# Sums of squares token by token, and half of the convolution moved ahead of the cached values, in a hybrid attention layer

## The chip, the cores and the metric

The kernel runs on the 8 cores of one Trainium2 chip. The cores exchange nothing: each holds an eighth of the prompt's queries and one of the eight sample streams, and works out all keys and values of the prompt for itself. The metric is the device time of the slowest core in microseconds, median of several executions.

## The reference, cut to what matters

```python
def rmsnorm(x, g):
    y = x * rsqrt(mean(x * x, axis=-1) + EPS)      # a sum of squares per token
    return y * g

def layer(x, prev_k, prev_v, prev_logf, prev_pool, prev_conv, ...):
    h = rmsnorm(x, norm_g)                          # 1024 channels
    pu, pg, q, k, v, ag, fl, cb, cc, cx, cgate = split(h @ w_in)
    a = (pool_mixer(pu) @ pool_w) * pool_scale * silu(pg)
    q, k = rmsnorm(q) , rmsnorm(k)                  # per head of 64
    F = cumsum(concat(prev_logf, log_sigmoid(fl + b_f)))
    o = softmax(q K^T / 8 + F_q - F_k, causal) V    # 8 heads
    b = o * silu(ag)
    z = cc * cx
    c = cb * conv3(z) * silu(cgate)                 # causal, width 3
    return x + concat(a, b, c) @ w_out
```

The prompt has 2,048 tokens, the sample 8 streams of 16 tokens over 1,024 cached ones.

## The kernel before

**First half, keys and values.** Eight groups of 256 tokens (the first has the 16 sample tokens too). Every product is made of three TensorE matmuls in a 32-bit format with short mantissa, high by high, high by low and low by high (`three`, L1272 to L1274), so each operand is split: ScalarE writes the high part, VectorE the low part (`x_high`, `x_low`, `w_high`, `w_low`). A group is four key pairs (`keys_out` empties them) and four value units (six in the first group; `value_out` empties them and scales by the token's reciprocal root, r_x). The root needs the sum of squares over the 1,024 channels, which lie on the partitions: ScalarE squares x (`x_squares`), VectorE adds over the eight channel tiles (`x_sums`, `x_reduce`), TensorE adds over the partitions with a column of ones (`x_total`, L1320), VectorE and GpSimd take the root (`token_scales`, `rstd`). The core's own tokens with their halo (e_raw, 400 columns) go through the same a second time after the second group (L837, L1023, L1352). All loads go through SyncE's queue, in program order: the nine parts of the key and value weights each wait for the part two before (`load_w`), then `load_x(1)`, small tensors, e_raw, and the later `load_x`.

**Second half, by written-out orders.** `SP_STEPS`, `POOL_STEPS`, `ACT_STEPS`, `DVE_STEPS` and `PE_STEPS` list what each engine does, in order; every step waits by semaphores. The input projection of the own tokens goes in 24 slabs of 128 columns (`SLABS`; ck and cv are the cached keys and values and take slab places), each with 24 matmuls, a load into a ring of four buffers, a split on ScalarE and VectorE, and an emptying. `norm` spreads the roots of queries (0 to 3) and keys (4 to 7) and scales them on VectorE. `forget` and `cache_forget` make the cumulative log gates; the second is a scan over 1,040 columns on 8 partitions. `scores (p, b, half)` is one of eight fills of the scores of head pair p, which ScalarE empties (L925); the first pair has one pair of banks, so each of its fills waits for the emptying of the one before. Per pair there follow `block_max`, `maxima`, `turn`, `spread`, `shift` (subtract the maximum), `exp`, `outputs`, `sum`, `sums`, `inverse`, `sums_spread`, `rescale`, `mix`. `out_begun` starts the output slabs on all inputs but the last; slabs 24 to 31 end them.

Of the kernel before, what the change touches and what calls it, by code (L numbers as in the profile page):

```python
# [75 lines left out]
NOUT = D // P  # L76
Q0 = 2 * DP
# [27 lines left out]
    ("scores", (0, 3, 1)), ("split", 15), ("split", 16), ("scores", (1, 0, 0)), ("split", 17),
    ("scores", (1, 0, 1)), ("exp", (0, 0)), ("slab", 14), ("exp", (0, 1)), ("exp", (0, 2)), ("scores", (1, 1, 0)),
    ("scores", (1, 1, 1)), ("scores", (1, 2, 0)), ("split", 18), ("exp", (0, 3)), ("split", 19),
    ("scores", (1, 2, 1)), ("slab", 17), ("scores", (1, 3, 0)), ("scores", (1, 3, 1)), ("split", 20),
    ("scores", (2, 0, 0)), ("scores", (2, 0, 1)), ("scores", (2, 1, 0)), ("scores", (2, 1, 1)),
    ("scores", (2, 2, 0)), ("exp", (1, 0)), ("slab", 18), ("scores", (2, 2, 1)), ("split", 21), ("exp", (1, 1)),  # L110
    ("scores", (2, 3, 0)), ("exp", (1, 2)), ("exp", (1, 3)), ("scores", (2, 3, 1)), ("split", 22),
    ("scores", (3, 0, 0)), ("split", 23), ("scores", (3, 0, 1)), ("slab", 21), ("scores", (3, 1, 0)),
    ("scores", (3, 1, 1)), ("scores", (3, 2, 0)), ("exp", (2, 0)), ("scores", (3, 2, 1)), ("exp", (2, 1)),
    ("exp", (2, 2)), ("slab", 22), ("exp", (2, 3)), ("scores", (3, 3, 0)), ("scores", (3, 3, 1)), ("slab", 23),
    ("exp", (3, 0)), ("exp", (3, 1)), ("exp", (3, 2)), ("exp", (3, 3)),
# [3 lines left out]
    ("q_squares", 0), ("split", 2), ("split", 3), ("q_sums", 0), ("q_squares", 1), ("q_sums", 1), ("split", 4),  # L119
    ("new_k_squares", 0), ("q_squares", 2), ("q_squares", 3), ("q_sums", 2), ("norm", 0), ("q_sums", 3),  # L120
    ("split", 5), ("new_k_sums", 0), ("logits", 0), ("norm", 1), ("norm", 2), ("norm", 3), ("norm", 4), ("norm", 5),
    ("norm", 6), ("norm", 7), ("split", 8), ("cache_forget", 0), ("split", 9), ("forget", 0), ("split", 10),
    ("slab", 8), ("sample_scores", 0), ("block_max", (0, 0)), ("split", 11), ("slab", 9), ("slab", 10),
    ("block_max", (0, 1)), ("pool", 0), ("slab", 11), ("block_max", (0, 2)), ("split", 14), ("pool", 1),
    ("sample_out", 0), ("block_max", (0, 3)), ("maxima", (0,)), ("split", 15), ("turn", (0,)), ("split", 16),
    ("shift", (0, 0)), ("shift", (0, 1)), ("block_max", (1, 0)), ("shift", (0, 2)), ("shift", (0, 3)), ("slab", 15),
    ("split", 17), ("sum", (0, 0)), ("sum", (0, 1)), ("sum", (0, 2)), ("slab", 16), ("sum", (0, 3)),
    ("block_max", (1, 1)), ("conv", 0), ("block_max", (1, 2)), ("sums", (0,)), ("block_max", (1, 3)), ("slab", 17),
    ("maxima", (1,)), ("split", 18), ("inverse", (0,)), ("turn", (1,)), ("split", 19), ("block_max", (2, 0)),
    ("rescale", (0,)), ("shift", (1, 0)), ("mix", (0,)), ("shift", (1, 1)), ("block_max", (2, 1)), ("split", 20),  # L130
    ("shift", (1, 2)), ("block_max", (2, 2)), ("shift", (1, 3)), ("sum", (1, 0)), ("sum", (1, 1)), ("sum", (1, 2)),
    ("sum", (1, 3)), ("split", 21), ("sums", (1,)), ("slab", 19), ("slab", 20), ("block_max", (2, 3)),
    ("inverse", (1,)), ("maxima", (2,)), ("split", 22), ("slab", 21), ("turn", (2,)), ("split", 23),
    ("rescale", (1,)), ("shift", (2, 0)), ("mix", (1,)), ("shift", (2, 1)), ("shift", (2, 2)), ("shift", (2, 3)),
    ("sum", (2, 0)), ("sum", (2, 1)), ("sum", (2, 2)), ("sum", (2, 3)), ("sums", (2,)), ("conv", 1), ("slab", 22),
    ("inverse", (2,)), ("block_max", (3, 0)), ("rescale", (2,)), ("mix", (2,)), ("block_max", (3, 1)),
    ("block_max", (3, 2)), ("block_max", (3, 3)), ("maxima", (3,)), ("slab", 23), ("turn", (3,)), ("shift", (3, 0)),
# [6 lines left out]
    ("slab", 0), ("slab", 1), ("q_sums", 0), ("slab", 2), ("q_sums", 1), ("slab", 3), ("norm", 0), ("q_sums", 2),  # L144
    ("norm", 1), ("q_sums", 3), ("new_k_sums", 0), ("slab", 4), ("norm", 2), ("slab", 5), ("norm", 3), ("norm", 4),
    ("norm", 5), ("norm", 6), ("norm", 7), ("forget", 0), ("slab", 7), ("slab", 8), ("scores", (0, 0, 0)),
    ("sample_scores", 0), ("slab", 9), ("scores", (0, 0, 1)), ("slab", 10), ("scores", (0, 1, 0)), ("pool", 0),
    ("scores", (0, 1, 1)), ("sample_turn", 0), ("scores", (0, 2, 0)), ("slab", 11), ("scores", (0, 2, 1)),
    ("slab", 12), ("scores", (0, 3, 0)), ("slab", 13), ("scores", (0, 3, 1)), ("pool", 1), ("sample_out", 0),
    ("scores", (1, 0, 0)), ("turn", (0,)), ("scores", (1, 0, 1)), ("spread", (0,)), ("slab", 14), ("slab", 15),  # L150
    ("scores", (1, 1, 0)), ("scores", (1, 1, 1)), ("slab", 16), ("scores", (1, 2, 0)), ("outputs", (0, 0)),
    ("scores", (1, 2, 1)), ("scores", (1, 3, 0)), ("slab", 17), ("outputs", (0, 1)), ("scores", (1, 3, 1)),
    ("outputs", (0, 2)), ("outputs", (0, 3)), ("scores", (2, 0, 0)), ("scores", (2, 0, 1)), ("inverse", (0,)),
    ("turn", (1,)), ("sums_spread", (0,)), ("scores", (2, 1, 0)), ("spread", (1,)), ("scores", (2, 1, 1)),
    ("scores", (2, 2, 0)), ("slab", 18), ("scores", (2, 2, 1)), ("slab", 19), ("scores", (2, 3, 0)),
    ("scores", (2, 3, 1)), ("outputs", (1, 0)), ("outputs", (1, 1)), ("slab", 20), ("outputs", (1, 2)),
    ("scores", (3, 0, 0)), ("outputs", (1, 3)), ("scores", (3, 0, 1)), ("inverse", (1,)), ("slab", 21),
    ("scores", (3, 1, 0)), ("turn", (2,)), ("scores", (3, 1, 1)), ("sums_spread", (1,)), ("spread", (2,)),
    ("scores", (3, 2, 0)), ("slab", 22), ("scores", (3, 2, 1)), ("scores", (3, 3, 0)), ("outputs", (2, 0)),
    ("slab", 23), ("outputs", (2, 1)), ("outputs", (2, 2)), ("scores", (3, 3, 1)), ("outputs", (2, 3)),  # L160
    ("inverse", (2,)), ("sums_spread", (2,)), ("out_begun", 5), ("out_begun", 4), ("turn", (3,)), ("out_begun", 3),
    ("spread", (3,)), ("out_begun", 1), ("out_begun", 2), ("outputs", (3, 0)), ("outputs", (3, 1)),
# [1531 lines left out]
```

## Time and profile before

| what | value |
|---|---|
| median of 3 runs | 420.48 us (419.22 to 420.81) |
| profiled execution, its own time | 419.45 us |
| its span, slowest core (core 1) | 417.9 us |
| spans of the eight cores | 410.7 to 417.9 us |
| TensorE busy, core 1 | 392.5 us, 94% of the span |
| VectorE, ScalarE, GpSimd busy | 219.5, 194.1, 66.2 us |
| bytes moved by DMA | 37.72 MB, mean 90 GB/s |

The profiled execution is core 1's. Its time exceeds its span by 1.55 us, which lie before the first and after the last instruction. A busy TensorE is not one at its peak: matmuls overlap and their ends are modelled, so the length of a step is read from start to start.

### The profile page before, as it was taken

The numbers are of one execution on the slowest core, as the hardware profiler recorded it, in microseconds if no ns is written. First come the engines' busy times: TensorE is split into PE (matmuls) and PEld (weight loads), VectorE is DVE, ScalarE is ACT, GpSimd is POOL, SyncE is SP. The second block draws the span as 40 slices with busy tenths as digits, with TensorE's granted clock in tenths as the row PEclk, the third lists the DMA queues.
The fourth block names the chain that finished last, engine by engine and source line by source line (L and its number), as shares of the span: only waits on it lengthen the run. The fifth ranks groups of instructions, "written<-read, shape, count | busy, mean of one in ns | idle before, by whom it ended". The sixth has DMA issues, their size and how long they took to land.

```text
span 417.9 us, 9148 instructions; the slowest of 8 cores (410.7 to 417.9 us)
## 1 busy us (share of the span) xinstructions
PE 392.5 (94%) x3355; PEld 359.5 (86%) x3355; DVE 219.5 (53%) x422; ACT 194.1 (46%) x411; POOL 66.2 (16%) x85
## 2 busy tenths in 40 slices
PE   0798989999999999999999999898799999999997
PEld 0798889999999999999999988486598898887885
DVE  2565553507337260613402534845698998976743
ACT  4666236153175533416125212366887895760400
POOL 1001020230300302030303643870000000000000
PEclk9988999999999999999999969889999999998999
DMA  6684030300303021030032633346432109524003
GB/s 145 214 258 160 0 102 2 100 2 3 103 0 102 2 61 41 2 103 0 2 105 98 237 118 102 82 176 204 152 103 62 43 28 234 99 92 169 2 0 108
DMA packets 19659, 37.72 MB, mean 90 GB/s; under 512 B 4472, under 2 KB 13336, under 8 KB 18720
## 3 DMA queue, kind: packets, MB, share of 16 engines
q1 hardware_dynamic: 19616, 37.14, 28.7%
q8 instruction: 28, 0.46, 0.4%
q14 instruction: 15, 0.12, 0.1%
HBM read 34.86 MB, written 2.27 MB: 89 GB/s over the span
## 4 chain that ended last, share of the span: by engine, by line
PE 89%; DMA 4%; ACT 2%; issue 2%; DVE 2%; SPq 0%; DVEq 0%; ACTq 0%
PE banks L1272 22%; PE banks L1274 20%; PE banks L1273 20%; PE banks L1572 7%; PE banks L1509 6%; PE banks L1561 4%; DMA wk_raw<-wk 2%; DMA x_raw<-xg 1%; ACT t L925 1%; PE banks L1312 1%; PE banks L1448 1%; PE banks L1331 1%; PE banks L1537 1%; PE banks L1371 1%; PE banks L1545 1%
## 5 line engine op out<-in xcount | busy, mean ns | idle before, releaser
L1272 PE MATMUL banks<-x_hi,wk_hi 128*128 128x256 f32 (+1 forms) x256 | 75.0, 293 | 13.7 <-DVE wk_lo L982 9.8
L1272 PE MATMUL banks<-wv_hi,x_hi 128*128 128x260 f32 (+1 forms) x272 | 78.3, 288 | 1.5 <-DVE wv_lo L982 1.5
L1273 PE MATMUL banks<-wv_lo,x_hi 128*128 128x260 f32 (+1 forms) x272 | 77.5, 285 | 0.0
L1274 PE MATMUL banks<-x_hi,wk_lo 128*128 128x256 f32 (+1 forms) x256 | 73.4, 287 | 0.0
L946 DVE TENSOR_REDUCE x_ss<-x_sq 128x256 f32<-128x1024 f32 (+1 forms) x15 | 29.5, 1964 | 79.9 <-ACT x_sq L763 79.9
L1274 PE MATMUL banks<-wv_hi,x_lo 128*128 128x260 f32 x224 | 63.4, 283 | 0.0
L1273 PE MATMUL banks<-x_lo,wk_hi 128*128 128x256 f32 x224 | 62.9, 281 | 0.0
L1272 PEld LDWEIGHTS banks<-x_hi,wk_hi 128*128 128x128 f32 x256 | 49.8, 194 | 14.2 <-issue 14.1
L925 ACT ACTIVATE t<-banks,neg_f,rk 128x256 f32<-128x256 f32 (+7 forms) x128 | 49.4, 478 | 14.4 <-PE banks L1511 13.5
L1272 PEld LDWEIGHTS banks<-wv_hi,x_hi 128*128 128x128 f32 (+1 forms) x272 | 50.4, 185 | 5.2 <-issue 4.8
L1272 PE MATMUL banks<-e_hi,slab_hi 128*128 128x272 f32 (+2 forms) x160 | 51.0, 319 | 0.0
L1273 PEld LDWEIGHTS banks<-wv_lo,x_hi 128*128 128x128 f32 (+1 forms) x272 | 50.4, 185 | 0.4
L1274 PEld LDWEIGHTS banks<-x_hi,wk_lo 128*128 128x128 f32 x256 | 49.8, 195 | 0.0
L1274 PE MATMUL banks<-e_hi,slab_lo 128*128 128x272 f32 (+2 forms) x160 | 48.9, 306 | 0.0
L1273 PE MATMUL banks<-e_lo,slab_hi 128*128 128x272 f32 (+2 forms) x160 | 48.9, 305 | 0.0
L1273 PEld LDWEIGHTS banks<-x_lo,wk_hi 128*128 128x128 f32 x224 | 42.2, 188 | 0.0
L1274 PEld LDWEIGHTS banks<-wv_hi,x_lo 128*128 128x128 f32 x224 | 42.1, 188 | 0.0
L771 ACT ACTIVATE k_raw<-banks 128x256 f32<-128x256 f32 x32 | 12.2, 381 | 64.4 <-PE banks L1274 64.4
L1272 PEld LDWEIGHTS banks<-e_hi,slab_hi 128*128 128x128 f32 x160 | 31.7, 198 | 3.0 <-issue 2.3
L655 POOL TENSOR_TENSOR r_x<-z_x,neg_half 128x2 f32<-128x2 f32 (+1 forms) x9 | 6.1, 683 | 177.6 <-DVE z_x L963 177.6
L1008 DVE TENSOR_TENSOR slab_lo<-slab_raw,slab_hi 128x1024 fp32r<-128x1024 f32 x20 | 24.3, 1223 | 17.6 <-ACT slab_hi L796 17.5
L788 ACT ACTIVATE v_raw<-banks,r_x 128x260 f32<-128x260 f32 x32 | 15.2, 475 | 38.3 <-PE banks L1274 37.9
(215 smaller groups left out, 723.0 us busy)
## 6 DMA issues: line engine op xcount, KB each, us to landing
slab_raw<-ws SPq DMA_DIRECT2D x20, 512.0 KB, 4.4
x_raw<-xg SPq DMA_DIRECT2D x7, 1024.0 KB, 6.6
slab_raw<-wo SPq DMA_DIRECT2D x8, 512.0 KB, 7.6
cached<-ck SPq DMA_DIRECT2D x2, 1024.0 KB, 5.9
cached<-cv SPq DMA_DIRECT2D x2, 1024.0 KB, 7.3
e_raw<-xe SPq DMA_DIRECT2D x1, 1600.0 KB, 10.3
x_raw<-xg SPq DMA_DIRECT2D x4, 272.0 KB, 4.5
x_res<-xr SPq DMA_DIRECT2D x1, 1088.0 KB, 7.1
```

What stands on the lines that cost most here:

```text
L655: return pool.tensor_tensor(dst, src, neg_half[0:src.shape[0], 0:src.shape[1]], ALU.pow)
L771: act.activation(k_raw[:, p, GROUP * g:GROUP * (g + 1)], bank[:, 0:GROUP], ACT.Copy)
L788: act.activation(dst, banks[0:rows, 2 + f, 0:VH], ACT.Copy, scale=r_x[0:rows, i:i + 1]).then_inc(v_taken, 1)
L925: done = score_out(p, f, a, lambda out, src, h, j: act.activation(out, src, ACT.Identity, bias=neg_f[:, h // 4, j, h % 4:h % 4 + 1], scale ...
L946: dve.tensor_reduce(x_ss[:, q, 0:gcols(g)], x_sq_at(g, q).rearrange("p k n -> p n k"), AX_X, ALU.add).then_inc(x_red, 1)
L1008: dve.tensor_tensor(slab_lo[b][:, :], slab_raw[b][:, :], slab_hi[b][:, :].bitcast(F32), ALU.subtract).then_inc(slab_l, 1)
L1272: pe.matmul(out, hi, rhi, start=first, stop=False)
L1273: pe.matmul(out, hi, rlo, start=False, stop=False)
L1274: return pe.matmul(out, lo, rhi, start=False, stop=last)
L1509: pe.matmul(out, k_raw[rows, p, P * j:P * j + P], q_n[rows, p, OWN * f:NOWN], start=True, stop=False)
L1561: mm = pe.matmul(banks[HD * a:HD * a + HD, 4, OWN * f:NOWN], v_raw[:, h // 4, j, vcols], cut(t[p % 2], a, f)[:, j % FT, :], start=(j == 0) ...
L1572: mm = pe.matmul(banks[:, slab_bank(n), 0:OS], slab_raw[buf(n)][:, P * e:P * e + P], mix_raw[:, e, :], start=(i == 0), stop=(i == KT - 1))
```

## The change

Two things are changed together. (1) The sums of squares. x is loaded a second time, token by token (`xt`, `st`, `et`, 20 transfers named `ROWS`, 512 KB each but one), and ScalarE squares a row tile of 128 tokens by 1,024 channels and adds along the row in one instruction (`row_squares`). `x_squares`, `x_reduce`, `x_sums`, `x_total` and the pass over the own tokens are gone; `low_x` of the first group lies over x like the others. The row loads stand in SyncE's queue: row 0 ahead of the last weight part, rows 1 and 2 ahead of `load_x(1)`, one or two ahead of or behind each later `load_x`. In the first group `w_high(8)` stands ahead of `keys_out(0, (3,))`, and `key_squares` one value unit later. (2) `SLABS` puts cc0, cx0, cb0, cg0 ahead of cv0, cv1 (and cg1 behind them), and all five order lists are new.

```diff
 SLABS = [("q", 0), ..., ("pg", 0), ("pg", 1),
-         ("cg", 0), ("cg", 1), ("cv", 0), ("cv", 1), ("cc", 0), ("cx", 0), ("cb", 0), ("ag", 0), ("cc", 1), ...
+         ("cc", 0), ("cx", 0), ("cb", 0), ("cg", 0), ("cv", 0), ("cv", 1), ("cg", 1), ("ag", 0), ("cc", 1), ...
+ROWS = [("x", 0), ("x", 1), ("s", 0), ("x", 2), ("x", 3), ("e", 0), ("e", 1), ("e", 3)] + [("x", i) for i in range(4, NT)]
+ROW_BUF = [0, 1, 2, 0, 1, 0, 1, 0, 1, 0, 1, 0, 1] + [0] * (len(ROWS) - 13)
...
             for i in range(4, len(W_PARTS)):
                 sp.wait_ge(w_in[i - 2], 16)
+                if i == len(W_PARTS) - 1:
+                    load_row(0)
                 load_w(i)
+            load_row(1)
+            load_row(2)
             load_x(1)
...
+            def load_row(j):
+                b = ROW_BUF[j]
+                earlier = [i for i in range(j) if ROW_BUF[i] == b]
+                if earlier:
+                    sp.wait_ge(row_done, earlier[-1] + 1)
+                ...
+            def row_squares(j):
+                ...
+                act.wait_ge(row_in[b], 16 * sum(ROW_BUF[i] == b for i in range(j + 1)))
+                act.activation(x_row[b][0:rows, :], x_row[b][0:rows, :], ACT.Square, accum_out=total).then_inc(row_done, 1)
...
             w_high(7)
-            keys_out(0, (2, 3))
+            row_squares(0)
+            keys_out(0, (2,))
             w_high(8)
+            keys_out(0, (3,))
+            row_squares(1)
+            row_squares(2)
             for g in range(NG):
...
             def token_scales(g):
-                dve.wait_ge(xs_mm, g + 1)
+                dve.wait_ge(row_done, ROWS.index(("s", 0) if g == 0 else ("x", 2 * g + 1)) + 1)
...
-                    if p == 0 and g:
-                        x_total(g)
...
 PE_STEPS (from the third query slab to the first spread)
-    ... slab 3, norm 0, q_sums 2, norm 1, q_sums 3, new_k_sums, slab 4, norm 2, slab 5, norm 3 to 7, forget, slab 7 (ck),
-    slab 8, scores 000, sample_scores, slab 9, scores 001, slab 10, 010, pool 0, 011, sample_turn, 020, slab 11, 021,
-    slab 12, 030, slab 13, 031, pool 1, sample_out, 100, turn 0, 101, spread 0, slab 14, slab 15, ...
+    ... slab 3, q_sums 2, norm 0, norm 1, q_sums 3, slab 4, new_k_sums, norm 2, norm 3, forget, slab 5, norm 4 to 7,
+    scores 000, slab 7 (ck), slab 8, sample_scores, 001, pool 0, slab 9, 010, sample_turn, 011, slab 10, 020, slab 11, 021,
+    slab 12, 030, slab 13, 031, slab 14, slab 15, 100, sample_out, turn 0, 101, spread 0, 110, 111, pool 1, 120, slab 16, ...
 DVE_STEPS (the same stretch: norms and gates)
-    ... norm 0, ..., logits, norm 1 to 7, split 8, cache_forget, split 9, forget, ...
+    ... norm 0, norm 1, q_sums 3, logits, norm 2, new_k_sums, norm 3, forget, cache_forget, norm 4 to 7, split 8, ...
```

The order lists are written here without quotes and brackets; "000" stands for ("scores", (0, 0, 0)).

## Rows read from the trace of the kernel before

**Rows 1.** TensorE's waits on core 1: total us, times, longest.
```profile
PE banks L1272 <- ACT k_sq L776: 3.9, 2, 2.7
PE banks L1509 <- ACT t L925: 3.4, 5, 1.3
PE banks L1371 <- ACT qs L886: 1.6, 1, 1.6
...
PE banks L1523 <- DVE m_b L1218: 0.9, 1, 0.9
PE banks L1432 <- DVE r_q L1116: 0.5, 1, 0.5
```

**Rows 2.** Stretches of the second half: busy us of each engine, clock, DMA.
```profile
262.00:304.00 42.00, 36.62 (x346) 27.88 (x347) 26.05 (x48) 27.47 (x61) 16.83 (x30) 0.92 0.47 153
304.00:375.30 71.30, 70.96 (x760) 62.55 (x758) 62.75 (x118) 54.44 (x115) 0.00 (x0) 1.00 0.36 92
```

**Rows 3.** Chain that ended last: start, us, what, in the first half.
```profile
76.01 1.61 PE banks L1352 x16
...
80.57 0.34 PE banks L1320 x4
```

**Rows 4.** TensorE in order of time: starts of the second and third value unit, stall of group 1.
```profile
33.59 0.36 PE L1272 MATMUL banks<-wv_hi,x_hi 128*128 128x260 f32 x1 [1.45 <-DVE wv_lo L982]
...
38.08 0.28 PE L1272 MATMUL banks<-wv_hi,x_hi 128*128 128x260 f32 x1
...
57.46 0.36 PE L1272 MATMUL banks<-x_hi,wk_hi 128*128 128x256 f32 x1 [1.29 <-ACT k_sq L776]
```

**Rows 5.** ScalarE in order of time, 29 to 56 us.
```profile
29.07 1.95 ACT L757 ACTIVATE wv_hi<-wv_raw 128x2080 fp32r<-128x2080 f32 x1
...
32.72 3.31 ACT L751 ACTIVATE x_hi<-x_raw,g_in 128x256 fp32r<-128x256 f32 x8 [1.70 <-DMA x_raw<-xg]
...
55.23 1.54 ACT L837 ACTIVATE e_sq<-e_raw 128x1600 f32<-128x1600 f32 x1 [3.16 <-DVE e_ss L1023]
```

**Rows 6.** VectorE in order of time, the low part of the last weights.
```profile
31.12 2.33 DVE L982 TENSOR_TENSOR wv_lo<-wv_raw,wv_hi 128x2080 fp32r<-128x2080 f32 x1 [2.90 <-ACT wv_hi L757]
```

**Rows 7.** Stretches around the last weights' load; the last number is GB/s.
```profile
22.00:24.00 2.00, 2.00 (x11) 2.00 (x10) 1.78 (x2) 1.69 (x4) 0.00 (x0) 0.53 0.54 117
24.00:32.00 8.00, 8.00 (x73) 7.64 (x71) 4.99 (x5) 4.29 (x8) 0.00 (x0) 1.00 0.84 271
```

**Rows 8.** TensorE in order of time, norms 2, 3 and 4 to 7.
```profile
250.42 0.88 PE L1448 MATMUL banks<-ident,r_q 128*64 128x128 f32 x12
255.80 0.88 PE L1448 MATMUL banks<-ident,r_q 128*64 128x128 f32 x12
256.61 3.29 PE L1448 MATMUL banks<-ident,r_own 128*64 128x128 f32 x48
```

**Rows 9.** VectorE: key norms (first, last), cache gates (first, last), carry of the gates.
```profile
257.60 0.48 DVE L1135 SCALAR_TENSOR_TENSOR k_own<-k_raw,gk_in,banks 128x256 f32<-128x256 f32 x1 [0.19 <-PE banks L1448]
...
261.48 0.37 DVE L1139 COPY sk_new<-k_own 128x16 f32<-128x16 f32 x1
...
262.90 0.16 DVE L1171 COPY lf_row<-banks 8x16 f32<-8x16 f32 x1
...
266.85 0.69 DVE L1175 TENSOR_SCALAR f_row<-f_row 8x1040 f32<-8x1040 f32 x1
...
268.80 1.77 DVE L1161 TENSOR_TENSOR carry<-carry,banks 128x8 f32<-128x8 f32 x7
```

**Rows 10.** VectorE: the work on one cx slab, from its start to the next split.
```profile
310.49 0.42 DVE L1082 TENSOR_TENSOR z<-banks,c_in 128x256 f32<-128x256 f32 x1
...
314.14 1.22 DVE L1008 TENSOR_TENSOR slab_lo<-slab_raw,slab_hi 128x1024 fp32r<-128x1024 f32 x1
```

**Rows 11.** The stretch 240 to 252 us on core 1, then on core 7; third last number the clock.
```profile
240.00:252.00 12.00, 11.46 (x76) 10.64 (x75) 5.01 (x20) 1.60 (x5) 4.93 (x5) 0.72 0.39 122
240.00:252.00 12.00, 11.46 (x99) 10.31 (x98) 5.10 (x21) 2.16 (x6) 6.02 (x7) 1.00 0.59 207
```

More of the change, by code:

```diff
@@ L105 @@
[L105 to L114, printed above, removed]
@@ L116 @@
+    ("slab", 22), ("scores", (3, 3, 1)), ("exp", (3, 0)), ("exp", (3, 1)), ("slab", 23), ("exp", (3, 2)),
+    ("exp", (3, 3)),
 ]
 DVE_STEPS = [
[L119 to L137, printed above, removed]
@@ new lines @@
+    ("q_sums", 3), ("logits", 0), ("norm", 2), ("new_k_sums", 0), ("norm", 3), ("forget", 0), ("cache_forget", 0),
+    ("norm", 4), ("norm", 5), ("norm", 6), ("norm", 7), ("split", 8), ("split", 9), ("sample_scores", 0),
+    ("split", 10), ("split", 11), ("slab", 8), ("block_max", (0, 0)), ("pool", 0), ("slab", 9),
+    ("block_max", (0, 1)), ("split", 12), ("split", 13), ("slab", 11), ("slab", 12), ("block_max", (0, 2)),
+    ("block_max", (0, 3)), ("maxima", (0,)), ("sample_out", 0), ("slab", 13), ("turn", (0,)), ("split", 16),
@@ new lines @@
+    ("shift", (0, 0)), ("shift", (0, 1)), ("shift", (0, 2)), ("shift", (0, 3)), ("block_max", (1, 0)), ("pool", 1),
+    ("sum", (0, 0)), ("sum", (0, 1)), ("sum", (0, 2)), ("block_max", (1, 1)), ("conv", 0), ("sum", (0, 3)),
+    ("block_max", (1, 2)), ("sums", (0,)), ("block_max", (1, 3)), ("slab", 16), ("maxima", (1,)), ("split", 17),
+    ("inverse", (0,)), ("turn", (1,)), ("split", 18), ("shift", (1, 0)), ("block_max", (2, 0)), ("shift", (1, 1)),
+    ("split", 19), ("slab", 17), ("split", 20), ("rescale", (0,)), ("shift", (1, 2)), ("block_max", (2, 1)),
@@ new lines @@
+    ("mix", (0,)), ("shift", (1, 3)), ("slab", 19), ("sum", (1, 0)), ("sum", (1, 1)), ("slab", 20),
+    ("block_max", (2, 2)), ("split", 21), ("sum", (1, 2)), ("sum", (1, 3)), ("block_max", (2, 3)), ("sums", (1,)),
+    ("maxima", (2,)), ("split", 22), ("slab", 21), ("turn", (2,)), ("split", 23), ("inverse", (1,)),
+    ("shift", (2, 0)), ("shift", (2, 1)), ("shift", (2, 2)), ("rescale", (1,)), ("block_max", (3, 0)),
+    ("shift", (2, 3)), ("sum", (2, 0)), ("conv", 1), ("mix", (1,)), ("sum", (2, 1)), ("sum", (2, 2)),
@@ L141 @@
 ]
 PE_STEPS = [
[L144 to L162, printed above, removed]
-    ("outputs", (3, 2)), ("outputs", (3, 3)), ("out_begun", 6), ("inverse", (3,)), ("sums_spread", (3,)),
+    ("slab", 0), ("slab", 1), ("q_sums", 0), ("slab", 2), ("q_sums", 1), ("slab", 3), ("q_sums", 2), ("norm", 0),
@@ new lines @@
+    ("slab", 15), ("scores", (1, 0, 0)), ("sample_out", 0), ("turn", (0,)), ("scores", (1, 0, 1)), ("spread", (0,)),
+    ("scores", (1, 1, 0)), ("scores", (1, 1, 1)), ("pool", 1), ("scores", (1, 2, 0)), ("slab", 16),
+    ("scores", (1, 2, 1)), ("outputs", (0, 0)), ("scores", (1, 3, 0)), ("outputs", (0, 1)), ("scores", (1, 3, 1)),
+    ("outputs", (0, 2)), ("scores", (2, 0, 0)), ("outputs", (0, 3)), ("inverse", (0,)), ("scores", (2, 0, 1)),
+    ("turn", (1,)), ("spread", (1,)), ("scores", (2, 1, 0)), ("slab", 17), ("scores", (2, 1, 1)),
@@ new lines @@
+    ("sums_spread", (0,)), ("slab", 18), ("slab", 19), ("scores", (2, 2, 0)), ("scores", (2, 2, 1)), ("slab", 20),
+    ("scores", (2, 3, 0)), ("outputs", (1, 0)), ("scores", (2, 3, 1)), ("outputs", (1, 1)), ("outputs", (1, 2)),
+    ("scores", (3, 0, 0)), ("slab", 21), ("outputs", (1, 3)), ("scores", (3, 0, 1)), ("turn", (2,)),
+    ("inverse", (1,)), ("spread", (2,)), ("scores", (3, 1, 0)), ("sums_spread", (1,)), ("slab", 22),
+    ("scores", (3, 1, 1)), ("scores", (3, 2, 0)), ("slab", 23), ("scores", (3, 2, 1)), ("outputs", (2, 0)),
@@ L164 @@
+    ("scores", (3, 3, 0)), ("outputs", (2, 1)), ("outputs", (2, 2)), ("scores", (3, 3, 1)), ("outputs", (2, 3)),
+    ("inverse", (2,)), ("sums_spread", (2,)), ("out_begun", 4), ("turn", (3,)), ("out_begun", 2), ("spread", (3,)),
+    ("out_begun", 3), ("out_begun", 5), ("outputs", (3, 0)), ("outputs", (3, 1)), ("outputs", (3, 2)),
+    ("out_begun", 1), ("outputs", (3, 3)), ("inverse", (3,)), ("out_begun", 6), ("sums_spread", (3,)),
     ("out_begun", 0), ("slab", 24), ("slab", 25), ("slab", 26), ("slab", 27), ("slab", 28), ("slab", 29),
```

213 lines of the change are left out of this document (101 added, 112 removed).

## The prediction

> **What bounds the kernel now.** I read the waits of TensorE first, then the stretches, then the chain, then the single engines in order of time where a step changes. The waits [rows 1] show how little TensorE stands still: what is left beside the start is 3.9 us for the emptied keys in the first two groups, 3.4 us for score fills that ScalarE has not yet emptied and 1.6 us for the sample queries. The stretches [rows 2] show two different regimes in the second half. From 262 to 304 us TensorE is busy 36.6 of 42 us and VectorE only 26.1: this is the sample attention with the first head pair's fills, and it has holes. From 304 to 375.3 us TensorE is busy 70.96 of 71.30 us, and VectorE 62.75: the steps there depend on each other, and between two dependent ones VectorE stands a further 0.2 us or so, so that its list, read from start to start, fills about 68.7 of the 71.3 us. Both engines are nearly full there. The chain [rows 3] shows the small sums of squares on TensorE's own path: 0.34 us per group for the column of ones, and 1.61 us once for the own tokens. Lastly the first group: TensorE starts its second value unit at 33.59 us after waiting for the last weights' low part, and the third at 38.08 [rows 4], and value outputs can't begin before x of the next group is split on ScalarE, 32.72 to 36.03 us [rows 5].
>
> **The change part by part. First, the sums of squares.** Removed from TensorE's path: seven times 0.34 us (groups 1 to 7; the first group's lay in a stall anyway), 2.4 us, and 1.6 us for the own tokens [rows 3], together 4.0. Removed with them: ScalarE's square of e_raw, 1.54 us, that waited 3.16 us for VectorE [rows 5] and held the keys of group 1 behind it, for which TensorE stood 1.29 us until 57.46 [rows 4]. That stall goes: -5.3 so far. A smaller one at about 20 us, where the keys' emptying stood behind a square, may lose 0.3; I leave it out.
>
> Added on ScalarE: 20 squares with a sum, in place of 15 of 128x1024 and two of 128x1600. The latter took 1.54 us [rows 5], and 1,024 columns by that ratio 1.0. What the sum adds, no row of this form shows: between nothing and as much again, so at most 20 us, spread over eight groups and under TensorE's matmuls. It is put at nothing; without that cover it would be those 20 us, 2.5 in a group. VectorE loses its reductions, which no wait of TensorE names [rows 1], so that is put at nothing too.
>
> Added on SyncE's queue: row 0 (512 KB) ahead of the last weight part, rows 1 and 2 (576 KB) ahead of x of group 1. Between 24 and 32 us the queue moved 271 GB/s [rows 7], so row 0 costs the last weights 1.9 us, and x of group 1 comes 4.0 us later. The weights: ScalarE took them up at 29.07 us, 1.95 us [rows 5], VectorE finished them at 33.45 [rows 6], TensorE began at 33.59. With 1.9 more TensorE begins at about 35.4; `w_high(8)` ahead of the last keys gives back nothing, as the load is what comes last. The x: 36.7 in place of 32.7, split by 40.0, then the first value output, so TensorE's third value unit can't begin before about 40.4. It began at 38.08 before. That is a loss of 2.3 us, by the later of the two. Bounds: 1.0, if the rows move in gaps (at 22 to 24 us the queue moved only 117 GB/s while a load was under way [rows 7]); 7.7 at that lower rate (1,088 KB by 117 GB/s is 9.5 us in place of the 4.0 us, and 5.5 us more). The Trainium skill (DMA: Bandwidth & Descriptors, Where 436 GB/s comes from) puts the ports of the 16 engines at 436 GB/s; an estimate by that page has row 0 cost 1.2 us, and the term would be 1.5. The 271 GB/s here are the measured ones. The later rows wait in the queue for squares that ScalarE does one group ahead: `load_x(3)` now stands behind a row that needs the last value unit of group 1, some 1.7 us late, then some 4 us of rows; x lands about 10 us into a group of 24 us and is split after the keys, at 12, so 2 us are left; at nothing. **First half: -5.3 + 2.3 = -3.0 us** (-4.3 to +2.4).
>
> **Second, the orders up to the first spread.** cc0, cx0 and cb0 come into this stretch and cg1 and pool 1 leave it. Slab 5 with its 400 columns takes 4.6 us between norms 2 and 3 [rows 8]; by that ratio cc0 and cx0 with 288 take 3.3 each, cb0 with 272 takes 3.1 and cg1 as much, and pool 1 is a single product, some 0.5: 6.1 us of TensorE work more. What it fills: of the 3.4 us of fills [rows 1] I find 0.6 left (fill 011 still waits, as ScalarE does two splits ahead of emptying 010), and the 0.9 us at the first `turn` [rows 1] go, as sample_out now has a fill behind it. What it opens: norms 4 to 7 now come after slab 5, and scores 000 directly behind them. VectorE goes from the gates' matmul through the carry (1.77, with its ends 2.4), the cache gates (262.90 to 267.54, 4.6) and four key norms (257.60 to 261.85, 4.2) [rows 9]: 11.2 us. TensorE has slab 5 (251.2 to 255.8, 4.6) and four norms, 3.3 [rows 8]: 7.9. It waits 3.3 us, where 1.6 us for the sample queries and 0.5 in the query sums were lost before [rows 1]. If a key norm takes only what its first and last instruction need, 0.48 and 0.37, the four take 3.4 and the wait is 2.5. So this stretch gains 2.8 + 0.9 + 2.1 - 3.3 = 2.5 us and takes up 6.1: it ends 3.6 us later.
>
> **Third, the orders behind it.** TensorE has 6.1 us less to do there, but VectorE doesn't: it loses the cx0 work, 3.65 us [rows 10], the cb0 product and one gate, and gains pool 1, cg1's gate and, ahead of the third `inverse`, two of the last pair's block maxima. Adding the steps of the new list by the old spacings I get 67.7 us to that `inverse`, where the old list has the 68.7 and 2.6 us of waits in its 71.3 [rows 2]. So the stretch can shrink by 1.0 (as many waits as now) to 3.6 us (none), not by 6.1. With TensorE idling, some waits go, as results come sooner; I take the middle, 2.3. **Second half: +3.6 - 2.3 = +1.3 us** (0 to +2.6, and lower by 0.8 if the norms are quick). Behind it the tail is full of output slabs in both versions, and nothing changes.
>
> **Sum.** -3.0 + 1.3 = -1.7, against the profiled execution's 419.45 us (span 417.9 and 1.55 around it): 417.7. That execution lies 1.0 below the median of the runs, 420.48, and 0.2 above their lowest. On the median's footing the sum is 418.8; I put the forecast between them, at **418.3**. A change under 0.5%, 2.1 us, can't be told from none here, so this stands at the edge.
>
> **The clock.** It isn't in the sum. In 240 to 252 us core 1 ran at a granted clock of 0.72, part of it at 1.2 GHz, and core 7 at 1.00, all of it at 2.4 [rows 11], with the same work: after the same query sums and norms one core fell and the other didn't. Core 1 lost 0.28 of 12 us, 3.4 us, in that way, and it is the slowest. The new order has a shorter run of small matmuls before slab 4 but a second one between slabs 4 and 5, and the 3.3 us pause. The Trainium skill (TensorE: Matmul & The Clock Gate, HAM oscillation) says that pauses of the array bring it back to half rate and that the next work pays; by that page the pause at scores 000 speaks against this order.
>
> **Rivals.** *The orders do fill the holes (20%).* The terms fall to their better ends: norms at 0.85 us (-0.8), VectorE without waits (-1.3 more), early loss 1.0 (-1.3 more). 418.3 - 3.4 = 414.9, down to 412.5 if the slowest core also meets no fall of the clock. For it: VectorE is idle 16 of 42 us in the stretch that gets the new work [rows 2]. Against: its list behind 304 us shrinks by 1 us only.
>
> *VectorE and the clock take the rest (20%).* VectorE keeps its 2.6 us of waits (+1.3) and the pause of scores 000 sends the array to 1.2 GHz on the slowest core; at the price of core 1 in [rows 11], up to 3.4 us; half of it, as one slab of 3 us is hit and not two. 418.3 + 1.3 + 1.7 = 421.3: no change to be told.
>
> *Slower: the early rows (17%).* Place: SyncE's queue from 22 us on. If rows 0 to 2 move at 117 GB/s, x of group 1 comes 9.5 us later, the third value unit starts at about 46, a loss of 7.7 in place of 2.3: 418.3 + 5.4 = 423.7. It decides from a delay of x of about 8 us on (+4.2). For it: eight cores load the same rows at the same time, and the 117 GB/s. Against: that stretch held waits between loads, and the 271 GB/s behind it.
>
> **How the numbers follow.** Forecast 43% (416 to 420), the rivals 20, 20 and 17. The forecast's own range straddles 418.4, a little more than half below: faster 0.20 + 0.24 = 0.44; same 0.19 + 0.20 = 0.39; slower 0.17. The range takes the forecast, the larger part of the first rival and all of the second, and the near end of the third: 413.5 to 422.8.
>
> **What would show it.** Right: no L1320 or L1352 of the old kind on TensorE and no stall at 57 us; the second value unit at about 35.4 and the third at 40.4; a wait of about 3 us ahead of scores 000 that ends with VectorE's key norms; fewer than 1 us of waits for score fills; from the first spread to the third sums_spread about 69 us, with TensorE idle 3 to 5 us in it and VectorE without long gaps. Wrong: TensorE still full behind 304 us, a start of the third value unit at 38 or at 46, or a stall that ends with a row's load.

## The result, and the profile after

The changed kernel takes 428.44 us (median of 4 executions, 425.48 to 430.01), the kernel before beside it 420.53. The ratio is 1.0172 with a 95% interval of 1.0117 to 1.0227: slower by some 7 us, where 418.3 us had been forecast. Executions in which one die was disturbed are left out of every ratio; of e3 two are left by that, and of e10 no time is compared and the profile's cores 2 to 7 are read.

The profiled execution lasted 425.48 us. Its slowest core is core 0, with a span of 424.0 us; before, it was core 1 with 417.9. The cores differ, so the stretches below are medians over the eight. TensorE's waits on core 0 [rows 1], in us, times, longest:

```profile
PE banks L1276 <- DVE wk_lo L997: 10.6, 2, 9.1
PE banks L1276 <- DVE wv_lo L997: 6.8, 1, 6.8
PE banks L1489 <- DVE sk_new L1143: 3.4, 1, 3.4
PE banks L1489 <- ACT t L957: 1.8, 3, 0.8
PE banks L1517 <- DVE s_acc L1247: 1.8, 1, 1.8
PE banks L1312 <- DVE mx L1226: 1.1, 2, 0.9
```

The waits for the sample queries and the first `turn` are gone, and of that for the emptied keys 0.3 us is left. In their place stand 6.8 us for the last weights, 3.4 us for the key norms ahead of scores 000, and two new ones ahead of the first `inverse` and the second `spread`. TensorE in order of time [rows 4], start and duration, at these places:

```profile
35.89 0.56 PE L1276 MATMUL banks<-wv_hi,x_hi 128*128 128x260 f32 x1 [6.81 <-DVE wv_lo L997]
...
40.82 0.39 PE L1276 MATMUL banks<-wv_hi,x_hi 128*128 128x260 f32 x1
...
261.42 1.23 PE L1489 MATMUL banks<-q_n,k_raw 64*128 64x256 f32 x4 [3.38 <-DVE sk_new L1143]
...
323.44 1.02 PE L1517 MATMUL banks<-twos,s_acc 128*128 128x1 f32 x8 [1.76 <-DVE s_acc L1247]
...
327.52 2.04 PE L1312 MATMUL banks<-ident,mx 128*128 128x128 f32 x8 [0.94 <-DVE mx L1226]
```

The durations show more than the waits do. The second value unit starts with 0.56 us for a product that took 0.36 before. The eight products of the spread take 2.04 us at 327.52, and 1.16 us for the first spread of the same kernel at 304.80. The windows of 4 us around the two pauses of the second half show why (busy us of each engine, then the granted clock, the DMA share and GB/s, as in [rows 11]):

```profile
256.00:260.00 4.00, 2.04 (x32) 1.41 (x28) 3.58 (x12) 0.00 (x0) 3.39 (x6) 1.00 0.74 309
260.00:264.00 4.00, 2.58 (x16) 1.68 (x20) 2.19 (x4) 0.56 (x3) 3.39 (x5) 0.59 0.01 2
264.00:268.00 4.00, 4.00 (x21) 1.16 (x14) 1.08 (x1) 2.82 (x5) 2.94 (x8) 0.56 0.00 0
268.00:272.00 4.00, 4.00 (x26) 3.07 (x24) 0.36 (x2) 1.28 (x1) 3.43 (x7) 1.00 0.89 261
...
320.00:324.00 4.00, 2.24 (x34) 1.77 (x34) 3.45 (x10) 3.06 (x7) 0.00 (x0) 1.00 0.01 4
324.00:328.00 4.00, 3.06 (x23) 2.38 (x23) 3.53 (x7) 3.66 (x8) 0.00 (x0) 0.69 0.00 0
328.00:332.00 4.00, 4.00 (x23) 3.28 (x22) 2.83 (x5) 0.43 (x1) 0.00 (x0) 0.50 0.00 0
```

TensorE stands still with the clock at first still at 1.00, which is 2.4 GHz, and when the wait is over it works at 1.2 GHz (0.50 is all of the time at that level). The busy time alone doesn't show it: at 328 to 332 us TensorE is busy for 4.00 of 4.00 us, at half the rate.

Medians over the cores, in us. The first column is the start of the third value unit and "end" the end of TensorE's last product; the others are the lengths of stretches. s0 is the first slab's first product, "spread" the first spread, "rec3" the end of the third sums_spread. A median is taken of each column by itself, so a row's columns need not add up to its end. "Clock lost" is one minus the granted clock, times the length, from s0 to rec3; it bounds what the clock cost from above, since idle time counts in it too.

| kernel | third value unit | to s0 | s0 to spread | spread to rec3 | rec3 to end | end | clock lost |
|---|---|---|---|---|---|---|---|
| before | 37.0 | 187.7 | 72.6 | 73.7 | 38.5 | 409.9 | 2.2 |
| forecast, as changes to before | 39.3 | 182.4 | 76.2 | 71.4 | 38.5 | | |
| changed | 40.3 | 183.2 | 79.2 | 76.0 | 39.4 | 418.8 | 9.5 |
| e1, sums alone | 39.8 | 182.5 | 74.6 | 73.4 | 38.2 | 408.4 | 3.5 |
| e2, orders alone | 37.2 | 187.7 | 79.7 | 75.0 | 37.9 | 418.8 | 8.7 |
| e12, changed, one pause filled | 41.5 | 182.5 | 76.3 | 76.0 | 37.3 | 414.1 | 6.1 |
| e3, changed, pauses filled | 40.1 | 182.5 | 76.2 | 73.8 | 37.3 | 411.8 | 1.7 |

The median core ends 8.9 us later; by their spans the slowest cores differ by 6.1. Each part of the first half came out within a microsecond of the forecast, though both on the same side: s0 is at 224.2 us (224.8 before), 0.6 us earlier and not 3.0. On cores 0 to 3 the granted clock falls to 0.81 for parts of that half (at 84 to 90 us on core 0, where e1 and e2 have 1.00), and their stretch to s0 is 183.8 to 184.8 us; on cores 4 to 7 it is 182.5, as in e1. The loss lies in the second half: 6.6 us up to the first spread and 2.3 behind it. From s0 to rec3, taken core by core, the median grew by 9.1 us (146.3 to 155.3). TensorE's idle time grew by 3.2 us (6.8 to 9.9) and the clock lost, an upper bound, by 7.4.

### The profile page after: what moved, and what is told of

It reads as the page before. It is cut to its first block, busy times and chain, and to the rows that moved or that the text cites. A ratio compares the mean times of both kernels' runs of the same rounds, so it can differ in the third digit from the quotient of the medians.

```text
span 424.0 us, 8980 instructions; the slowest of 8 cores (416.9 to 424.0 us)
## 1 busy us (share of the span) xinstructions
PE 394.3 (93%) x3305; PEld 358.3 (85%) x3305; DVE 180.6 (43%) x396; ACT 195.8 (46%) x433; POOL 68.4 (16%) x85
## 4 chain that ended last, share of the span: by engine, by line
PE 81%; DMA 7%; DVE 6%; issue 3%; ACT 2%; SPq 0%; DVEq 0%; ACTq 0%
PE banks L1276 20%; PE banks L1278 18%; PE banks L1277 18%; PE banks L1552 8%; PE banks L1489 5%; PE banks L1541 3%; DMA wv_raw<-wv 3%; DMA wk_raw<-wk 2%; PE banks L1312 2%; DMA x_raw<-xg 1%; PE banks L1319 1%; ACT e_hi L873 1%; PE banks L1351 1%; PE banks L1428 1%; PE banks L1517 1%
## 5 line engine op out<-in xcount | busy, mean ns | idle before, releaser
L1278 PE MATMUL banks<-wv_hi,x_lo 128*128 128x260 f32 (+1 forms) x272 | 77.8, 286 | 0.0
L1278 PE MATMUL banks<-x_hi,wk_lo 128*128 128x256 f32 (+1 forms) x256 | 74.3, 290 | 0.0
L1277 PE MATMUL banks<-x_lo,wk_hi 128*128 128x256 f32 (+1 forms) x256 | 74.2, 290 | 0.0
L1276 PEld LDWEIGHTS banks<-x_hi,wk_hi 128*128 128x128 f32 x256 | 50.7, 198 | 11.5 <-issue 11.4
L971 DVE SCALAR_TENSOR_TENSOR x_lo<-x_raw,g_in,x_hi 128x256 fp32r<-128x256 f32 (+1 forms) x64 | 26.7, 483 | 72.0 <-ACT x_hi L779 71.8
L1278 PEld LDWEIGHTS banks<-wv_hi,x_lo 128*128 128x128 f32 (+1 forms) x272 | 50.7, 186 | 0.4
L1278 PEld LDWEIGHTS banks<-x_hi,wk_lo 128*128 128x128 f32 x256 | 50.8, 198 | 0.0
L1277 PEld LDWEIGHTS banks<-x_lo,wk_hi 128*128 128x128 f32 x256 | 50.6, 198 | 0.0
L1489 PE MATMUL banks<-q_n,k_raw 64*128 64x256 f32 (+7 forms) x256 | 31.2, 358 | 5.7 <-DVE sk_new L1143 3.4
```

What stands on the lines that cost most here:

```text
L971: dve.scalar_tensor_tensor(low_x(g, k)[:, 0:W], x_raw[b][:, k, 0:W], g_in[:, k:k + 1], x_hi[b][:, k, 0:W].bitcast(F32), ALU.mult, ALU.subt ...
L1276: pe.matmul(out, hi, rhi, start=first, stop=False)
L1277: pe.matmul(out, hi, rlo, start=False, stop=False)
L1278: return pe.matmul(out, lo, rhi, start=False, stop=last)
L1489: pe.matmul(out, k_raw[rows, p, P * j:P * j + P], q_n[rows, p, OWN * f:NOWN], start=True, stop=False)
```

## The experiments

**e1 and e2: the change taken apart.** e1 has the sums of squares and row loads of the changed kernel, and slabs and orders of the kernel before; e2 has the reverse.

```
e1:  SLABS, SP_STEPS, POOL_STEPS, ACT_STEPS, DVE_STEPS, PE_STEPS  <- kernel before
e2:  the kernel before, with the same six lists                   <- changed kernel
```

> The squares token by token and their loads as in the changed kernel; slabs and all orders as before. From the profile after, TensorE's third value unit begins at 40.3 us (median of the cores) in place of 37.0, and the stretch from there to the first slab takes 183.2 us in place of 187.6: together 1.1 us less. Theory that the loss lies in the orders: the second half is that of the kernel before (185 us from the first slab to the end), and the time is 419 to 420.5 us, within 0.5% of before. Rival, that the squares' loads and ScalarE's work also disturb the second half or the clock there: 424 us or more.

> Slabs and all orders as in the changed kernel; the sums of squares as before. Theory that the loss lies in the orders: from the first slab to the first spread 79 us in place of 72.6, from there to the third sums_spread 75.7 in place of 73.6, and 428 to 430 us in all. Rival, that the loss comes from the early row loads: 421 to 423 us, the +1.3 us forecast for the orders.

e1: 417.07 us, ratio 0.9936 (0.9905 to 0.9967), so 2.7 us faster: a little more than expected. e2: 426.77 us, ratio 1.0181 (1.0101 to 1.0261), a little less than its 428 to 430 us. The orders carry the whole loss, and the sums alone would have been a gain. The two ratios multiply to 1.0116, below the changed kernel's 1.0172, but the intervals leave room for that; neither profile shows the falls to 0.81. The waits of e2's slowest core are those of the changed kernel's second half, with the old first half:

```profile
PE banks L1272 <- DVE wk_lo L982: 9.9, 1, 9.9
PE banks L1509 <- DVE sk_new L1139: 4.8, 1, 4.8
PE banks L1272 <- ACT k_sq L776: 3.3, 2, 2.0
PE banks L1272 <- DVE wv_lo L982: 2.4, 1, 2.4
PE banks L1537 <- DVE s_acc L1243: 1.9, 1, 1.9
```

**e3 and e12: work that nobody reads in the pauses.** Two theories of the orders' loss. First: the waits and VectorE's list set the time, and the clock falls in time that is idle anyway. Second: each pause sends TensorE to 1.2 GHz for what follows, and that is the loss. To tell them apart, TensorE gets products in its pauses that write into a bank which the next slab overwrites. All waits stay. e3 fills four places, e12 only the one ahead of scores 000.

```diff
+def keep_busy(bank, count):
+    for i in range(count):
+        pe.matmul(banks[:, bank, 0:GROUP], e_hi[:, i % KT, 0:P], e_hi[:, i % KT, 0:GROUP], start=True, stop=True)
...
 if n == (0, 0, 0):
+    emptied(pe, slab_before(8))
+    keep_busy(slab_bank(8), 28)
     pe.wait_ge(mask_done, 2)
```

> The changed kernel, with products whose results nobody reads (256 columns each) put on TensorE into its own pauses: 32 ahead of the second value unit, 28 ahead of scores 000, 14 ahead of the first inverse, 7 ahead of the second spread; all waits stay. Theory that the falls of the granted clock behind the pauses cost the time: the clock behind these places stays near 1.00 where it was 0.72 to 0.87, the stretch from the first slab to the first spread is 1.7 to 3.3 us shorter, that from there to the third sums_spread 2 to 3.5 us shorter, and the time is 421 to 424 us. Rival, that the waits and VectorE's list alone set the time: the clock stays up and the stretches are as long as before within 1 us, 427 to 429 us. Second rival, that the clock falls for another reason than the pauses: it falls as it did.

> The changed kernel with the 28 products ahead of scores 000 alone. If each pause pays for its own fall: from the first slab to the first spread 76 to 77 us as in e3, but from there to the first sums_spread 31.7 as in the changed kernel, and the second value unit behind its 5 to 7 us of waiting at 1.2 GHz; the time 1.5 to 3.5 us below the changed kernel's, 424 to 426 us. Rival, that one state of the clock is carried from stretch to stretch: the later stretch is shortened too.

e3: 417.47 and 418.78 us in the two executions, where the changed kernel had 425.48 to 430.01: a larger gain than expected, though two executions are too few for an interval. The clock lost between s0 and rec3 is 1.7 us on the median core, where the changed kernel has 9.5. Around the filled places of the second half, 258 to 266 and 320 to 335 us, no core falls; the falls that are left stand elsewhere, on three cores at 267 to 274 us. e12: 421.50 us, ratio 1.0055 (1.0033 to 1.0078) against 1.0172 for the changed kernel: 28 products that nobody reads are worth about 1.2% or 5 us by these ratios, and no less than 0.4% by the ends of their intervals. That is more than was expected; part of it may be the falls to 0.81 in the changed kernel's profile, which e12's doesn't have. By the table the place itself gave 2.9 us (79.2 to 76.3; 3.4 against e2), and the stretch behind the spread stayed at 76.0. So each place pays for its own fall, and the second theory holds. The products behind the filled pause show it most plainly. Scores 000 begin at 261.42 us in the changed kernel and at 261.74 in e12 (core 0), as the wait for the key norms ends no sooner; the 16 products on the cached keys that follow are the same in both:

```profile
263.67 3.64 PE L1351 MATMUL banks<-cached,qs 128*32 128x512 f32 x16
...
262.93 1.92 PE L1355 MATMUL banks<-cached,qs 128*32 128x512 f32 x16
```

The first line is the changed kernel's, the second e12's. Over the eight cores they take 2.36 to 3.64 us in the one and 1.92 to 1.93 in the other. The windows of e12, core 0, at the same times:

```profile
256.00:260.00 4.00, 4.00 (x47) 3.57 (x46) 3.58 (x11) 0.00 (x0) 3.36 (x5) 1.00 0.29 102
260.00:264.00 4.00, 3.53 (x35) 2.40 (x38) 2.51 (x5) 1.30 (x4) 3.18 (x6) 1.00 0.00 0
264.00:268.00 4.00, 4.00 (x33) 3.07 (x25) 1.81 (x1) 2.09 (x4) 3.32 (x7) 1.00 0.28 34
...
320.00:324.00 4.00, 3.14 (x24) 2.56 (x24) 3.52 (x8) 2.58 (x6) 0.00 (x0) 0.82 0.00 0
324.00:328.00 4.00, 3.06 (x14) 2.42 (x14) 2.42 (x3) 2.12 (x4) 0.00 (x0) 0.50 0.00 0
```

The filled pause keeps 1.00, the one that wasn't filled falls to 0.50 as before.

**e4: the first group's sums as they were.** Rows 0 to 2 aren't loaded at all; group 0 takes ScalarE's squares, VectorE's sums and the column of ones as in the kernel before. Orders as before.

```diff
-                if i == len(W_PARTS) - 1:
-                    load_row(0)
                 load_w(i)
-            load_row(1)
-            load_row(2)
             load_x(1)
...
+            x_squares(0)
             w_high(4)
+            x_squares(1)
```

> Slabs and orders as before; the squares token by token for groups 1 to 7 and the own tokens, but the first group's as in the kernel before, so that no row is loaded ahead of the last weights or of x of group 1. Theory that the early loads cost 3.3 us and the sums gain 4.4: the second value unit begins at 33 us and the third at 37 as before, the stretch to the first slab is 183 us, and the time is 415 to 417 us. Rival, that row loads and squares cost elsewhere what they gain: 420 us.

414.30 us, ratio 0.9852 (0.9801 to 0.9902): clearly faster than the kernel before, a little more than expected. The third value unit begins at 35.5 us, s0 at 218.0 (224.8 before).

**e5 and e6: real work in the pauses.** If the pauses are the trouble, slabs could fill them. Slab 7 was moved ahead of scores 000 and slab 17 ahead of the first `inverse`, its splits right behind those of slab 16.

```diff
-("norm", 7), ("scores", (0, 0, 0)), ("slab", 7),
+("norm", 7), ("slab", 7), ("scores", (0, 0, 0)),
...
-("outputs", (0, 3)), ("inverse", (0,)),
+("outputs", (0, 3)), ("slab", 17), ("inverse", (0,)),
```

> The changed kernel with two slabs moved into its pauses, no work added: the cached keys (slab 7) ahead of scores 000, and slab 17 ahead of the first inverse, with its splits on ScalarE and VectorE right behind those of slab 16. Theory that the pauses and the falls of the clock behind them cost the time: from the first slab to the first spread 73 to 76 us in place of 79.2, from there to the first sums_spread 25.5 to 28.5 us in place of 31.7, and 418 to 422 us. Rival, that VectorE's list sets the time there: both stretches stay within 1.5 us of the changed kernel's, 425 to 428 us, the pauses standing behind the moved slabs instead.

> e5 and the first group's squares as before the change (as in e4). If both gains add, e5's time less the 4.3 us of the front: 414 to 418 us. Rival, that the second half takes the front's gain back, as its pauses end with loads or VectorE: e5's time less 2 us or less.

Both missed: e5 430.35 us, ratio 1.0217 (1.0168 to 1.0265), e6 426.14 us, 1.0125 (1.0089 to 1.0161). The two gains add (e6 is 4.2 us below e5), but the moves cost rather than gave. e5's waits on core 0:

```profile
PE banks L1487 <- ACT t L955: 4.6, 2, 3.8
PE banks L1349 <- ACT qs L916: 4.3, 1, 4.3
...
PE banks L1274 <- DVE wv_lo L995: 3.8, 1, 3.8
```

Slab 7 waits for the sample queries as long as scores 000 had waited for the key norms: both come behind the last key norm. And ScalarE now stands in its list before slab 17 has been loaded (core 4, ScalarE in order of time):

```profile
310.27 1.06 ACT L824 ACTIVATE slab_hi<-slab_raw 128x1024 fp32r<-128x1024 f32 x1 [5.68 <-DMA slab_raw<-ws]
```

The fills behind that split are late, TensorE's pause for them ends at 306 us on core 0 and 313 on core 4, and the clock lost from s0 to rec3 is 10.7 us. The pauses moved and took their falls along. This speaks for the second theory too, but it is no way to get the time back.

**e7, e8, e9, e11: versions without the falls.** e7 is e4 with 12 such products ahead of the cached keys and 7 ahead of the third sums_spread; e8 is the orders of the change with e4's first group and the fills of e3's second half; e9 and e11 add more places to e7.

```diff
 if kind == "ck":
+    emptied(pe, slab_before(8))
+    keep_busy(slab_bank(8), 12)
     pe.wait_ge(qs_done, 2)
```

> e4 (orders as before) with products that nobody reads in two pauses: 12 ahead of the cached keys, where TensorE waits 1.4 us for the sample queries, 7 ahead of the third sums_spread, where it waits 0.9. Theory of the clock: of the falls at 254 to 272 us and at 362 to 370 us some go, and the time is 1 to 3 us below e4: 411.5 to 413.5. Rival, that the falls there follow from the small products of norms and query sums and not from the waits: as e4, 414 to 415 us.

> Slabs and orders as in the changed kernel, the first group's squares as before the change, and the products that nobody reads in the pauses of the second half (28, 14 and 7, as in e3). With the clock up, the median core ended 411.8 us in e3; less the 4.6 us that e4's third value unit came earlier: 407 us there and 413 to 414 us in all. Rival, that the clock falls in another place once the front is shorter: 416 us or more.

> e7 with more products that nobody reads: 16 ahead of the second value unit of the first group (TensorE waits 1.4 to 2.8 us there), 11 ahead of scores 011 (1.3 us), 5 ahead of scores 100 (0.6 us), 7 ahead of the first turn (0.9 us). Theory of the clock: the falls at 32 to 44 us and at 288 to 298 us go, and the time is 1 to 3 us below e7's 412.8: 410 to 412 us. Rival, that what is left of the falls stands behind small products or that the products added delay the work behind: 412.5 us or more.

> e9 without the 11 products ahead of scores 011: there they waited 2.3 us for a slab's bank that VectorE had not yet emptied, a pause that e7 does not have. What is left beside e7: 16 products ahead of the second value unit, 5 ahead of scores 100, 7 ahead of the first turn. If that wait was what e9 lost, the stretch from the first slab to the first spread is again 73 us or less (78.1 in e9), the front is as in e9 (8.9 us from the first to the third value unit, 10.3 in e7), and the time is 410.5 to 412.5 us. Rival, that the added products themselves delay: 414 us as e9.

e7: 412.79 us, ratio 0.9823 (0.9793 to 0.9853), the best of all. It can't be told from e4 by the intervals. e8: 417.43 us, 0.9919 (0.9883 to 0.9955): TensorE's last product ends at 407.6 us on the median core, as expected (407), but the slowest core's span is 413.6, and the slowest makes the time, which missed the 413 to 414 us expected. With their pauses filled and the better front the changed orders still stay behind the old ones in e7. e9 missed its 410 to 412 us: 414.38 us, 0.9890 (0.9857 to 0.9922). Its filling ahead of scores 011 had itself to wait for a bank, a pause that e7 lacks (core 5):

```profile
PE banks L1378 <- DVE mix_raw L1104: 2.3, 1, 2.3
```

e11, without that place, has 74.4 us from s0 to spread (78.1 in e9, 72.9 in e7) and a front of 9.8 us from the first to the third value unit (8.9 in e9, 10.3 in e7), but 414.27 us, 0.9891 (0.9846 to 0.9936), a miss too: the stretch came back only in part, and the time is not below e7's. More filling than in e7 gained nothing that can be measured; on five cores of e11 the clock still falls between 234 and 244 us, among the small products of query sums and norms.

**e10: the price of a pause by itself.** e4 with a wait for GpSimd in the dense keys of groups 3 to 6, and 32 products with 2 columns in group 7. These groups last 24.1, 24.7, 24.1 and 24.1 us in e4, and group 7 lasts 24.1.

> e4 with four pauses put into the dense keys of groups 3, 4, 5 and 6, where TensorE has no wait and each group takes 24.2 us: ahead of the second pair's keys it waits for a chain of 1, 2, 4 and 7 fills on GpSimd (each estimated at 0.5 to 1 us); and in group 7, at the same place, 32 products with 2 columns (0.1 us each) without any wait. Theory that a pause costs more than its length by a fall of the clock behind it: the longer of the groups 3 to 6 grow by their pause and by 1.7 us or more besides, and the clock behind these pauses shows 1.2 GHz. Rival: each group grows by its pause alone and the clock stays at 2.4 GHz. The small products tell whether busy but light work does the same: then group 7 grows by more than their own length.

The pauses came out longer than meant, as GpSimd had its own 2.9 us of work ahead of the fills: 5.2, 12.3, 5.0 and 7.0 us. Beyond its pause each group grew by 1.7 to 2.5, 1.0 to 2.4, 1.6 to 2.4 and 2.2 to 2.6 us (cores 2 to 7). The price doesn't follow the length. Core 4 in windows:

```profile
100.00:104.00 4.00, 0.08 (x1) 0.11 (x1) 0.00 (x0) 0.00 (x0) 3.77 (x3) 0.97 0.44 157
104.00:108.00 4.00, 4.00 (x22) 4.00 (x23) 0.00 (x0) 0.00 (x0) 0.00 (x0) 0.60 0.02 4
108.00:112.00 4.00, 4.00 (x36) 4.00 (x36) 0.00 (x0) 1.27 (x4) 0.00 (x0) 1.00 0.00 0
...
236.00:240.00 4.00, 4.00 (x25) 4.00 (x24) 0.00 (x0) 0.00 (x0) 0.63 (x1) 0.61 0.00 0
240.00:244.00 4.00, 4.00 (x20) 4.00 (x21) 0.00 (x0) 0.00 (x0) 0.00 (x0) 0.50 0.00 0
```

and its small products in order of time:

```profile
234.12 11.13 PE L1321 MATMUL banks<-ones,ident 128*128 128x2 f32 x64
```

In the first 4 us behind the first pause TensorE did 22 products where the next 4 us hold 36. The last two windows hold no pause at all: the small products keep TensorE busy for 4.00 of 4.00 us, and the clock falls to 0.50 under them. Group 7 lasted 37.6 us, 13.5 more than in e4, of which the small products are 11.1 on this core; the products behind them, still at 0.50, account for the rest.

## Why the prediction was wrong, step by step

**The sums of squares: right.** From the third value unit to s0 the forecast took off 5.3 us; the changed kernel has 4.5 less, e1 and the changed kernel's cores 4 to 7 5.2. No product with the column of ones is left, and the stall of group 1 [rows 4] is gone. A row's square with its sum takes 1.06 us and 0.18 for the total, near the low end of the bound, and none of it shows on TensorE:

```profile
27.39 1.06 ACT L793 ACTIVATE x_row<-x_row 128x1024 f32<-128x1024 f32 x1 [2.73 <-DMA x_row<-xt]
28.36 0.18 ACT L793 ACTIVATION_READ_ACCUMULATOR x_row<-x_row 128x1 f32 x1
...
31.38 1.94 ACT L785 ACTIVATE wv_hi<-wv_raw 128x2080 fp32r<-128x2080 f32 x1 [2.23 <-DMA wv_raw<-wv]
...
36.12 3.30 ACT L779 ACTIVATE x_hi<-x_raw,g_in 128x256 fp32r<-128x256 f32 x8
```

**The early rows: the wait right, dearer by a microsecond.** The second value unit was put at 35.4 us and the third at 40.4; the median cores have 35.1 and 40.3. That the times agree so well is chance: they were worked out for core 1, whose third unit began at 38.1 us before, and the median core's at 37.0. The weights were taken up at 30.6 us on the median core (28.1 before), x of group 1 at 35.5 (31.7): 2.4 and 3.8 us later, where 1.9 and 4.0 had been taken from the 271 GB/s of [rows 7]. The loss at the third value unit is 3.3 us on the medians (2.8 in e1) in place of 2.3. In all the first half gave 2.5 us in e1 where 3.0 had been forecast, and 0.6 in the changed kernel with its falls to 0.81. The prediction's estimate by the Trainium skill (DMA: Bandwidth & Descriptors, Where 436 GB/s comes from), 1.2 us for row 0, was further off than the trace's own rate. It took the rate of the ports. For transfers between HBM and SBUF the same section of the Trainium skill gives a lower limit, about 358 GB/s for a core, and an estimate from that puts the row at 1.5 us. The term of 1.5 us that the prediction drew from the ports' rate doesn't follow from its own two paths either: weights 1.2 us later move the third value unit by 1.2, and x 2.6 us later by less.

**Up to the first spread: the waits right, the time wrong.** Forecast 3.6 us later; e2 has 7.1, the changed kernel 6.6. The wait of 3.3 us ahead of scores 000 that ends with the key norms is there: 3.4 us on core 0, 3.4 to 4.0 on the other cores but two, which have 4.8. VectorE's chain is the one of [rows 9], one step after the other:

```profile
250.31 1.76 DVE L1165 TENSOR_TENSOR carry<-carry,banks 128x8 f32<-128x8 f32 x7 [0.90 <-PE banks L1439]
...
254.10 2.31 DVE L1178 TENSOR_TENSOR_SCAN f_row<-one_row,lf_row 8x1040 f32<-8x1040 f32 x1
...
257.14 0.46 DVE L1139 SCALAR_TENSOR_TENSOR k_own<-k_raw,gk_in,banks 128x256 f32<-128x256 f32 x1
...
260.47 0.70 DVE L1143 COPY sk_new<-k_own 128x16 f32<-128x16 f32 x1
```

The query wait and that of the first `turn` are gone as forecast; score fills still wait 1.8 us, not 0.6. With the pause filled (e12, e3) the stretch is 3.7 and 3.6 us longer than before: the forecast's own number, though in part by luck, as the score fills' 1.2 us too many must have been made up elsewhere.

**Behind it: the idle time right, the time wrong.** Forecast 2.3 us less, with TensorE idle 3 to 5 us. The idle time is 4.6 us on the median core (0.5 before), and the stretch is 2.3 us longer. The stretches of [rows 2] on core 0 now:

```profile
262.00:303.70 41.70, 40.61 (x370) 32.03 (x367) 20.39 (x41) 23.24 (x49) 17.09 (x31) 0.89 0.43 141
303.70:375.30 71.60, 67.55 (x668) 57.99 (x670) 61.91 (x107) 54.31 (x111) 0.00 (x0) 0.93 0.34 85
```

VectorE's work is as much as it was (62.75 us there, 61.91 here), which fits the forecast that it keeps TensorE from gaining what it no longer has to do. But the second row's clock is 0.93 where it was 1.00. With the pauses filled the stretch is 73.8 us (e3) and 72.4 (e8), 0.1 more and 1.3 less than before. The 2.3 us of this term don't come back whole even then; why the last 1.0 to 2.4 us are missing, the runs don't show.

**The clock: the step that failed.** "It isn't in the sum": the fall of the clock behind the pauses was put at nothing. The forecast worked out two new idle places, 3.3 us ahead of scores 000 and 3 to 5 us behind the first spread, and [rows 11] showed what a fall costs, but only a rival got a price for it, and that for one place and half a fall: 1.7 us. From s0 to rec3 the clock lost is 8.7 us in e2, 2.2 before. Taken together and core by core, the two stretches last 155.1 us in e2 on the median core, where the forecast comes to 147.6 (76.2 and 71.4): 7.5 us more. With the places filled they last 151.4 us (e3) and 149.6 (e8). So filling the pauses gave back 3.7 to 5.5 us, from half to three quarters of what the forecast missed, while all waits stayed. The Trainium skill (TensorE: Matmul & The Clock Gate, HAM oscillation) says that pauses bring the array back to half rate and that what comes next pays; the forecast quoted it and left its price out. e10's groups, 1.0 to 2.6 us dearer than their pauses, agree with the page.

**The rivals.** The one that joined VectorE's waits and the clock had the mechanism, at one place of two and at half its price, and put at 421.3 us. That the orders fill the holes didn't happen. That the early rows decide didn't either: e1 is faster than the kernel before.

What stays open: whether the fall at scores 000 comes from the pause alone or from the pause and the small products of the norms ahead of it together. Filling the pause removes it; e10 shows that small products can bring one too.

## What to carry to other kernels

When a new order leaves TensorE idle, price the idle time and the fall of the clock behind it as two terms, once for every new pause: here a pause of 5 to 12 us cost 1.0 to 2.6 us more than its length. Before an order is judged, fill its pauses with products that nobody reads; what comes back was the clock's and not the dependences'. Of a change in two parts run each alone: here one part was a gain and the other a loss, and the gain alone, with its first group left as it was, is 1.5% faster than the kernel before.

## What the runs showed of the hardware

- 28 products that nobody reads, in a pause of 3.4 to 4.8 us, shortened the stretch around it by 2.9 us: the 16 products on the cached keys behind it took 1.92 us in place of 2.36 to 3.64 (changed kernel against e12).
- A pause of 12.3 us cost no more beyond its length (1.0 to 2.4 us) than one of 5.2 us (1.7 to 2.5) (e10).
- TensorE can be busy without a gap and still fall to 1.2 GHz: 11 us of products with 2 columns did it (e10).
- The last weight part of 1,040 KB took 8.2 to 10.1 us from issue to landing with row 0's 512 KB issued just ahead of it, and 5.9 to 8.0 us before (all eight cores).
